# The last round of experts taken out of the loop, its y added to x by products, and the residual stage folded in

## The edit

The last round of the loop stands behind the loop. Its y is not stored: it stays in SBUF (over `hs`), and TensorE multiplies it by a matrix `spread_to`, which holds each token's weight at its slot of the last round, so that the product is what has to be added to x. The plan makes that matrix and an `early_weight`, which is the weight of a token's choice, or zero where its row belongs to the last round. The eight gathers read the rows of all earlier rounds; they are issued once the last round's gate product is done and land in the buffer of the gate weights. First-choice rows are added to x while the last round runs, second-choice rows tile by tile behind the last y, ahead of the spread product of the tile. The stage "moe_residual" is gone: norms, turns and output stores stand in "experts". The order of the gathers is now all first choices, then all second choices. The semaphores that "moe_residual" cleared are cleared in "attn_out".

```diff
+            for c in chip.used:
+                sp.sem_clear(c.sem)
...

...
+        link(dve.tensor_tensor_scan(slot[:, :], chip.ones, chip.ones, 0.0, ALU.mult, ALU.add))
+        link(dve.tensor_tensor(to_slot[:, :], last[:, E - 1:E], last[:, E - 2:E - 1], ALU.max))
+        link(dve.tensor_scalar(to_slot[:, :], to_slot[:, :], -float(P), P + 1.0, ALU.mult, ALU.add))
+        link(dve.tensor_scalar(in_last[:, :], rowf[:, :], to_slot[:, 0:1], None, ALU.add))
+        early = early_weight[:, :, :].rearrange("p n t -> p (n t)")
+        link(dve.tensor_scalar(early, in_last[:, :], 1.0, None, ALU.is_lt))
+        link(dve.tensor_tensor(early, early, weight[:, :, :].rearrange("p n t -> p (n t)"), ALU.mult))
+        for n, half in enumerate((spread, other)):
+            for t in range(TILES):
+                at = n * TILES + t
+                dve.tensor_scalar(half[:, t, :], slot[:, :], in_last[:, at:at + 1], weight[:, n, t:t + 1], ALU.is_equal, ALU.mult
+                                  ).then_inc(*half_spread.inc())
+        dve.wait_ge(*half_spread.at(2 * TILES))
+        dve.tensor_tensor(spread[:, :, :], spread[:, :, :], other[:, :, :], ALU.add).then_inc(*spread_ready.inc())
+
...
+
+    spread_to = st.sb("spread_to", [P, SEQ])
+    spread_turned, spread_moved = st.count("spread_turned"), st.count("spread_moved")
+    last_down, last_y, last_spread = st.count("last_half_summed"), st.count("last_y_ready"), st.count("last_y_spread")
+    last_rows = hs[:, :, :].rearrange("p k n -> p (k n)")
+    fetched, by_token = chip.rows_fetched, wg[:, :, :, :].rearrange("p s k n -> p (s k n)").rearrange("p (a d) -> p a d", d=D)
+    after = wu[:, :, :, :].rearrange("p s k n -> p (s k n)").rearrange("p (a d) -> p a d", d=D)
+    once, table_read = [st.count(f"tile{t}_once") for t in range(TILES)], st.count("gathers_begun")
+    last_banks = [(0, 1), (2, 3), (6, 7), (4, 5)]
+    last_layer = i + 1 == DEPTH
+    norm = TileNorm(chip, st, x, fm, lambda t: once[t].at(4), last_banks, after[:, 0:2, :], after[:, 2, :],
+                    rows=None if last_layer else (mod[:, 1, :], mod[:, 0, :]))
...
-        with sp.Fori(2, n) as p:
+        with sp.Fori(2, n - 1) as p:
             seats = first_two(p)
             sp.wait_ge(*gathered.at(p))
             load_rows(p + 1)
             load("moe_w_down", wd, down_done, down_loaded, p, seats)
+        seats = first_two(n - 1)
+        load("moe_w_down", wd, down_done, down_loaded, n - 1, seats)
+        if last_layer:
+            sp.dma_start(g[:, :], io["norm_rows"][2 * DEPTH:2 * DEPTH + 1, :].to_broadcast([P, D])).then_inc(*gain_loaded.inc(16))
+            for t in range(TILES):
+
+                sp.wait_ge(*norm.normed.at(t + 1))
+                sp.dma_start(out[0, t * P:(t + 1) * P, :], by_token[:, t, :]).then_inc(*stored.inc(16))
+            sp.wait_ge(*stored.at(16 * TILES))
...
-        with pool.Fori(0, rounds_of(pool)) as p:
+        n = rounds_of(pool)
+        with pool.Fori(0, n - 1) as p:
             pool.wait_ge(*yready.at(p + 1))
             pool.dma_start(rows[bass.ds(p * P, P), :], y[:, :]).then_inc(*ystored.inc(16))
             pool.wait_ge(*ystored.at(16 * p + 16))
             pool.sem_inc(yfree.sem, 1)
+
+        pool.wait_ge(*gate_done.at(n + 1))
+        pool.sem_inc(*table_read.inc())
+        for at in range(2 * TILES):
+            pool.indirect_dma_start(out=by_token[:, at, :], out_offset=None, in_=rows,
+                                    in_offset=bass.IndirectOffsetOnAxis(ap=row_of[:, at:at + 1], axis=0)
+                                    ).then_inc(*fetched[at].inc(16))
...
-        def one_round(p, turn_last=False):
+        def one_round(p, first=False, final=False):
...
-            if not turn_last:
+            if not first and not final:
...
+            if first:
+                pe.wait_ge(*spread_ready.at(1))
+                for t in range(TILES):
+                    ins = pe.transpose(B[3][:, t * P:(t + 1) * P], spread[:, t, :], chip.ident)
+                ins.then_inc(*spread_turned.inc())
...
                 ins = side_by_side(B[4 + d], FC, hidT, wd, slice(d * BANK, (d + 1) * BANK))
-            ins.then_inc(*down_done.inc())
-            if turn_last:
+                if final:
+                    ins.then_inc(*last_down.inc())
+            if not final:
+                ins.then_inc(*down_done.inc())
+            if first:
                 turn(p + 1)
         n = rounds_of(pe)
-        one_round(0, turn_last=True)
-        with pe.Fori(1, n) as p:
+        one_round(0, first=True)
+        with pe.Fori(1, n - 1) as p:
             one_round(p)
+        one_round(n - 1, final=True)
+
+        pe.wait_ge(*spread_moved.at(1))
+        for t in range(TILES):
+            for d in range(2):
+
+                pe.wait_ge(*last_y.at(1 if (t, d) == (0, 0) else 2))
+                pe.matmul(B[last_banks[t][d]][:, :], spread_to[:, t * P:(t + 1) * P], last_rows[:, d * BANK:(d + 1) * BANK],
+                          start=True, stop=True).then_inc(*last_spread.inc())
+        if not last_layer:
+            for t in range(TILES):
+                norm.turn(pe, t)

...
-            if fill_last:
+            if first:
+                act.wait_ge(*spread_turned.at(1))
+                act.activation(spread_to[:, :], B[3][:, :], ACT.Copy).then_inc(*spread_moved.inc())
                 act.wait_ge(*up_done.at(p + 2))
...
         n = rounds_of(act)
-        one_round(0, fill_last=True)
-        with act.Fori(1, n) as p:
+        one_round(0, first=True)
+        with act.Fori(1, n - 1) as p:
             one_round(p)
+        one_round(n - 1, final=True)
+        for t in range(TILES):
+            norm.squares(act, t)
+            norm.root(act, t)
+            if t and not last_layer:
+                norm.move(act, t - 1)
+        if not last_layer:
+            norm.move(act, TILES - 1)

...
-        with dve.Fori(0, rounds_of(dve)) as p:
-
+
+        def hide(p):
             dve.wait_ge(*silued.at(p + 1))
             dve.wait_ge(*up_done.at(p + 2))
             dve.tensor_tensor(dealt(hid[:, :], FC), B[1][:, :].rearrange("p (q k) -> p q k", k=FC),
                               act_out[:, :].rearrange("p (q k) -> p q k", k=FC), ALU.mult).then_inc(*hidden.inc())
+        n = rounds_of(dve)
+        with dve.Fori(0, n - 1) as p:
...
+        def add_gathered(choice, t):
+            at = choice * TILES + t
+            dve.wait_ge(*fetched[at].at(16 * (i + 1)))
+            if choice:
+                dve.wait_ge(*once[t].at(1))
+            dve.scalar_tensor_tensor(x[:, t, :], by_token[:, at, :], early_weight[:, choice, t:t + 1], x[:, t, :], ALU.mult, ALU.add
+                                     ).then_inc(*once[t].inc())
+
+        hide(n - 1)
+        for t in range(TILES):
+            add_gathered(0, t)
+        for d in range(2):
+            cols = slice(d * BANK, (d + 1) * BANK)
+            dve.wait_ge(*last_down.at(d + 1))
+            dve.tensor_tensor(last_rows[:, cols], B[4 + d][:, :], gate_row[:, cols], ALU.mult).then_inc(*last_y.inc())
+
+        def add_last(t):
+            add_gathered(1, t)
+            dve.wait_ge(*once[t].at(2))
+            for d in range(2):
+                cols = slice(d * BANK, (d + 1) * BANK)
+                dve.wait_ge(*last_spread.at(2 * t + d + 1))
+                dve.tensor_tensor(x[:, t, cols], x[:, t, cols], B[last_banks[t][d]][:, :], ALU.add).then_inc(*once[t].inc())
+
+        def finish(t):
+            if not last_layer:
+                norm.norm(dve, link, t)
+                return
+            r = norm.ss[:, t:t + 1]
+            dve.wait_ge(*norm.rooted.at(t + 1))
+            link(dve.reciprocal(r, r))
+            if t == 0:
+                dve.wait_ge(*gain_loaded.at(16))
+            dve.scalar_tensor_tensor(by_token[:, t, :], x[:, t, :], r, g[:, :], ALU.mult, ALU.mult).then_inc(*norm.normed.inc())
+        add_last(0)
+        add_last(1)
+        for t in range(TILES):
+            norm.ask(dve, t)
+            if t + 2 < TILES:
+                add_last(t + 2)
+            finish(t)
...
-        used = chip.take_dirty()
...
-        with chip.stage("moe_residual") as st:
-            rows = st.sb("rows", [P, 2 * TILES, D])
```

More of the change, by code:

```diff
@@ L2690, in _, with plan @@
         dve.tensor_tensor(routed[:, :, :], choice[:, 0], choice[:, 1], ALU.add).then_inc(*routed_ready.inc())
-def plan(chip, st, choice, routed, routed_ready, h, hs, first_filled, row_of, rows_placed, counts, counted):
+def plan(chip, st, choice, routed, routed_ready, h, hs, first_filled, row_of, rows_placed, counts, counted, weight, early_weight,
+         spread, spread_ready):
     E = EXPERTS
@@ L2706, in plan @@
     ranked, placed, turned, taken = st.count("ranked"), st.count("placed"), st.count("turned"), st.count("hot_ready")
-    tabled = st.count("tables_done")
+    tabled, half_spread = st.count("tables_done"), st.count("spread_halves")
```

(37 more changed lines are left out.)

## The program it belongs to

```python
def hier_moe(h, ...):
    ...
    e_val, e_sel = lax.top_k(fine, TOP_E)
    gate = (p_top * jax.nn.softmax(e_val, axis=-1)).reshape(-1)
    ...
    def expert_block(args):
        xb, e = args
        return (jax.nn.silu(xb @ w_gate[e]) * (xb @ w_up[e])) @ w_down[e]

    y_rows = lax.map(expert_block, (x_rows, block_expert)).reshape(n_rows, d)
    y_rows = y_rows * row_gate[:, None].astype(y_rows.dtype)
    out = jnp.zeros((n_tok + 1, d), y_rows.dtype).at[row_token].add(y_rows)[:n_tok]
    return out.reshape(bsz, seq, d)
...
        x = x + g2[:, None, :] * hier_moe(h, ...)
    return rmsnorm_2(x, final_norm_g)
```

## The kernel as it stood

| | before |
|---|---|
| time, median of 3 runs (lowest to highest) | 3832.85 us (3825.98 to 3836.42) |
| the profiled execution's own time, and its span | 3834.55 us, 3832.9 us |
| PE busy | 3315.6 us (87%) |
| DVE busy | 1565.0 us (41%) |
| DMA bytes moved | 696.58 MB, mean 182 GB/s |
| 2711 to 2761 us (end of layer 0): PE, DVE busy; DMA share | 17.53, 23.34 us of 50; 0.26 |
| 3788 to 3833 us (end of layer 1): PE, DVE busy; DMA share | 8.20, 17.89 us of 45; 0.43 |

### Its profile

One profiled execution on the slowest core, in us unless ns is written; L12 is line 12 of the kernel. 1 busy time (PEld: TensorE's weight loads), 2 busy tenths in 40 slices (PEclk: granted clock), 3 DMA queues, 4 the chain that ended last, 5 costly groups with the idle time before them and its releaser, 6 DMA issues. The chain is left out here.

```text
span 3832.9 us, 42949 instructions
## 1 busy us (share of the span) xinstructions
PE 3315.6 (87%) x16432; PEld 1591.2 (42%) x16433; DVE 1565.0 (41%) x2979; ACT 705.9 (18%) x1420; POOL 304.2 (8%) x327
## 2 busy tenths in 40 slices
PE   8999898899899999789889877778599878778775
PEld 4454443684445444367344522223243344323221
DVE  2335456564323555666457400000249774100002
ACT  2132303110113330311011100000132352000001
POOL 0001010001000001000100000000117520000000
PEclk9999999999999999899999889999799899899998
DMA  2214462104221236100522499999424412999996
GB/s 92 88 39 147 157 223 63 29 2 151 71 71 39 72 104 195 46 24 2 200 88 84 186 419 428 428 428 369 150 101 152 110 56 82 389 429 423 429 429 275
DMA packets 208617, 696.58 MB, mean 182 GB/s; under 512 B 22760, under 2 KB 106216, under 8 KB 183248
## 3 DMA queue, kind: packets, MB, share of 16 engines
q1 hardware_dynamic: 179088, 589.43, 40.1%
q0 software_dynamic: 29376, 105.05, 7.5%
HBM read 636.14 MB, written 58.28 MB: 181 GB/s over the span
## 5 line engine op out<-in xcount | busy, mean ns | idle before, releaser
L348 PE MATMUL bank<-fm,w 128*128 128x512 f32 (+1 forms) x912 | 399.9, 600 | 13.0 <-DMA w<-in_ab_w_in 6.6
L2891 PE MATMUL bank<-experts_wu,experts_hs 128*64 128x512 f32 x1120 | 275.5, 649 | 71.7 <-DMA experts_wu<-in_moe_w_up 71.7
L348 PE MATMUL bank<-w,fm 128*128 128x512 f32 (+2 forms) x768 | 317.2, 569 | 6.2 <-DMA w<-in_w_in 6.2
L2891 PE MATMUL bank<-experts_wg,experts_hs 128*64 128x512 f32 x1120 | 270.9, 639 | 54.5 <-DMA experts_wg<-in_moe_w_gate 44.9
L2956 DVE TENSOR_TENSOR fm<-bank,fm 128x512 f32<-128x512 f32 x35 | 37.0, 1056 | 650.3 <-PE bank L2891 650.3
L2891 PE MATMUL bank<-experts_wd,fm 128*64 128x512 f32 x1120 | 254.8, 608 | 47.6 <-issue 27.1
L348 PEld LDWEIGHTS bank<-fm,w 128*128 128x128 f32 (+1 forms) x912 | 173.2, 191 | 237.4 <-issue 222.8
L729 PE MATMUL bank<-fm,side_w 128*128 128x512 f32 x512 | 250.9, 615 | 6.7 <-DMA side_w<-in_w_in 5.3
L348 PEld LDWEIGHTS bank<-w,fm 128*128 128x128 f32 x768 | 144.0, 198 | 179.2 <-issue 154.6
L2891 PEld LDWEIGHTS bank<-experts_wu,experts_hs 128*64 128x64 f32 x1120 | 85.4, 148 | 259.7 <-issue 167.1
L2891 PEld LDWEIGHTS bank<-experts_wg,experts_hs 128*64 128x64 f32 x1120 | 94.7, 147 | 226.8 <-issue 223.5
(11 more groups left out here) (488 smaller groups left out, 4613.8 us busy)
## 6 DMA issues: line engine op xcount, KB each, us to landing
experts_wg<-in_moe_w_gate SPq DMA_DIRECT2D x64, 2048.0 KB, 19.5
experts_wu<-in_moe_w_up SPq DMA_DIRECT2D x64, 2048.0 KB, 18.7
experts_wd<-in_moe_w_down SPq DMA_DIRECT2D x64, 2048.0 KB, 19.6
ada_w<-in_ada_w POOLq DMA_DIRECT2D x96, 512.0 KB, 4.8
expert_rows<-fm POOLq DMA_DIRECT2D x35, 512.0 KB, 10.4
fm<-expert_rows SPq DMA_DIRECT2D x33, 512.0 KB, 21.5
w<-in_w_in SPq DMA_DIRECT2D x16, 1024.0 KB, 7.3
side_w<-in_w_in SPq DMA_DIRECT2D x32, 512.0 KB, 3.9
```

What stands on the lines that cost most here:

```text
L348: ins = pe.matmul(bank, lhsT, rhs, start=(n == 0), stop=(n == len(todo) - 1))
L2891: ins = pe.matmul(bank[rows, :], lhs[:, k, rows], weights[:, s, k, cols], start=(k == 0), stop=(k == chunks - 1))
```

## Timing with the edit

Run time went down by 0.8%.

| | before | after |
|---|---|---|
| time, median (lowest to highest), 4 runs each | 3834.64 us (3825.98 to 3840.09) | 3803.76 us (3795.99 to 3812.98) |
| ratio, 95% interval | | 0.992 (0.9896 to 0.9943) |
| profiled execution's own time, span | 3834.55 us, 3832.9 us | 3812.98 us, 3811.1 us |
| DMA bytes moved | 696.58 MB | 694.52 MB |

The kernel became faster by 0.8% (0.57 to 1.04%). Both columns are medians of four runs; the first three of before gave the 3832.85 us from which the forecast counts. The execution that was profiled after the change is the slowest of its four, so its span shows 21.8 us of gain where the medians show 30.9.

What follows compares the result with a forecast made beforehand. The prediction took serial chains at both expert layers' ends, with no engine always busy, as the bound. Gains of 14.2 and 13.2 us, 27.4 less 2 for costs, given as 25.5, from 3832.85 us made 3807 us, range 3797 to 3818.

Steps and rivals of the forecast that it cites:

- The wait for store, boundary and gather goes off the path: Ends of both expert layers: VectorE's wait from y to first add (13.6 us layer 1, 11.4 layer 0) leaves the path.
- the new order of the norms: End of the expert layers: reordering the norms gives back under a microsecond.
- a second wait of 1.19 us: Layer 0's end: 1.19 us after the first add, counted with 11.4 us and half of y as 13.2 us gain.
- Gathers that start when the last round's gate product ends: Layer 1: gathers start at 3780.6, one each 1.28 us; the eighth lands at about 3797, when the down product ends.
- First-choice adds under the down products, half of y too: Last round, VectorE: four adds, 5.1 us, fit under 7 us of down products; half of y, 0.6 us, too.
- The adds behind y as long as before: VectorE behind y: four gathered adds and eight half-row adds, some 0.65 us each, take as long as before.
- The spread matrix costs nothing: Plan of each layer: about 4 us more VectorE work, hidden in 18.3 us idle before the first hidden product.
- Entry of the last round: Each layer's last round, now in code of its own: entering it costs 0 to 2 us per layer.
- The strongest way to the other side: Last round: instruction stalls and gathers taking weight bandwidth, over 15 us per layer together, 3845 us; chance of slower 0.03.

Runs made afterwards that it cites:

- second trace: The changed kernel, unchanged, run again on the chip of other runs: 3808.24 us beside 3833.11 of the kernel before, ratio 0.9937 (0.9914 to 0.9961).

## Review

### Why the prediction was right in its sum, and where steps of it were not

**The main cause.** The kernel is faster by 0.8% because the gathers of the earlier rounds' rows and the first half of the adds now run under the last round, which is possible because the last y stays in SBUF and no gather has to wait for its store. With the gathers alone moved behind the last down product, everything else as changed, the time was that of the kernel before (ratio 1.0008, 0.9989 to 1.0027), where the changed kernel had 0.9937 on the same chip. Behind the last down product the changed kernel took 27.01 us (layer 0) and 21.56 us (layer 1), where before it was 39.96 and 35.69; with late gathers it was 41.29 and 35.00. There the first add of layer 1 did begin 5.07 us after the down product instead of 14.92 before, but the part behind it grew from 20.77 to 29.93 us: the scaling of y and the adds of the product (6.4 us) and waits for gathers and products (3.6 us) came into it. In the changed kernel the adds of the product take the place of the four first-choice adds, which are done by then. The kernel with late gathers also held the scaling of y behind the late adds, so it shows the worth of early gathers in this order of the adds and no other.

**The wait for store, boundary and gather goes off the path: 14.2 us in layer 1, 13.2 in layer 0.** Right in size. Measured from the end of the down product, 14.1 us (15.2 in a second trace) and 12.95 (12.95). In layer 1 of the first trace two small parts were off and cancelled: y was ready 0.5 us later than before, where 0.6 us sooner was forecast, and the new order of the norms gave back 1.1 us, which was called less than one and left out of the sum. In layer 0 a second wait of 1.19 us was counted as a gain of its own; before, the first add came 27.25 us ahead of the next stage's first load, and after, the end of y came 26.27 us ahead of it, so that wait and the norms gave 1.0 us together. The prediction read the wait as one piece, from y to the first add. The runs split it: leaving the last store out of the kernel before took 5.2 and 6.1 us off, and VectorE still waited 7.59 us for boundary and gather in layer 1.

**Gathers that start when the last round's gate product ends.** This step missed. They start 4.7 us (layer 0) and 6.4 us (layer 1) after it, because the table has to hold the y of the round before, and that store took 10.05 us in layer 1 to land beside the last weight load. There the last gather was issued at 3789.76, after the down product had ended, where the forecast had it landed by then. It cost little: y was finished 1.9 us after the down product instead of 0.65, and 2.5 us after it in layer 1 of the kernel with turns added to the wait; in layer 0, and in layer 1 of the second trace, whose down product took 8.78 us, it was 0.7. First-choice rows come first, and each second-choice row lands before its tile's turn.

**First-choice adds under the down products, half of y too.** Right in three of the four layers traced; in layer 1 of the first trace the fourth add ended 0.7 us after the down product and all of y came behind it. What hiding them is worth: with those four adds put behind y, the part behind the down product grew by 4.8 us in layer 0 and 3.7 to 4.8 in layer 1; the forecast had 5.1 of work.

**The adds behind y as long as before.** Right. From y to the end it was 3811.1 - 3791.42 = 19.7 us, from the first add to the end before 3832.9 - 3812.13 = 20.8.

**The spread matrix costs nothing.** Not borne out by the times. In the trace the matrix is ready 15 us before TensorE wants it and nothing waits for it, yet the kernel before with only that work added took 3838.42 us beside 3833.11 (ratio 1.0016, 1.0003 to 1.0029). Where the few microseconds go stays open.

**Entry of the last round, 0 to 2 us per layer for new instructions.** The size was about right, the reason was wrong. The last round's gate product follows the loop without a gap in both layers (2700.77 and 3766.06, where the down product before it ends). What costs, by what the counts show, is the turn (transpose) of the next tokens, which the last round no longer has: TensorE waits idle for the hidden product, and then the down product took 8.76 us at a granted clock of 0.81 in one layer of each trace of the changed kernel, 7.09 us at 1.00 in the other. With eight turns put into that wait it was 7.09 us in both; over all traces it was slow in 6 of 8 layers without a turn there and in none of 8 with one. A slow product cost about 1.6 us in layer 0; in layer 1 it cost 0.6, as y waited for late gathers behind the fast one. The Trainium skill, page "TensorE: Matmul & The Clock Gate", Part 1, says that a monitor sets TensorE's clock by how busy it has been of late; the traces agree in that filling the wait kept the clock at 1.00.

**The sum and the noise.** 25.5 us was forecast (27.4 less 2, which is 25.4), 3807 us. The ends give 25.4 us in the first trace: 27.1 behind the down products, less 1.7 for the slow one. That the two agree so closely is in part luck, as the small misses above cancel. The two timings say 30.9 and 24.9 us. Much of what lies between runs is not the change: round 1 of each layer was turned between 44 and 57 us after the row numbers in kernels of both kinds. Not all of that reaches the end: in the two traces of the changed kernel these stretches differ by 12.6 us together, the spans by 7.0. Where the 5 us above the forecast in the first timing come from is not shown.

**The strongest way to the other side** had stalls on new instructions and starved weights. Neither came: the last up product ran right behind the gate product, and ahead of the down product TensorE was idle for 0.69 us, for ScalarE's copy and not for weights, in both layers.

### What to carry to other kernels

A serial end of store, stage boundary and gather is worth its whole length only if the gather can start earlier; keep the last result on the chip, read the older ones from memory while it is computed, and add the ones that landed first while the last product runs. Without that early start the way over SBUF gained nothing here, as it brings adds of its own. Ask of such a gather what it really waits for, as the store of the last-but-one result may be later than the product that frees its buffer. Work that is left out of an engine's wait as useless can cost clock on the product behind it.

### What the runs showed of the hardware

**The time of the indirect gathers' issue depends on VectorE.** With no add beside them, a gather's issue took GpSimd 0.94 to 1.01 us; beside the adds of two SBUF inputs it took up to 1.98 us. Layer 0 of the changed kernel:

```profile
2716.36 0.94 POOL L2918 DMA_INDIRECT experts_wg<-expert_rows,experts_row_of  x1 [0.30 <-issue]
...
2716.87 1.28 DVE L3059 SCALAR_TENSOR_TENSOR x<-experts_wg,early_weight,x 128x1024 f32<-128x1024 f32 x1 [1.11 <-DMA experts_wg<-expert_rows,experts_row_of]
...
2717.60 1.36 POOL L2918 DMA_INDIRECT experts_wg<-expert_rows,experts_row_of  x1 [0.30 <-issue]
...
2719.01 1.28 DVE L3059 SCALAR_TENSOR_TENSOR x<-experts_wg,early_weight,x 128x1024 f32<-128x1024 f32 x1 [0.86 <-DMA experts_wg<-expert_rows,experts_row_of]
2719.27 1.85 POOL L2918 DMA_INDIRECT experts_wg<-expert_rows,experts_row_of  x1 [0.30 <-issue]
```

The eight issues took 12.2 us here (2712.53 to 2724.72) and 9.75 us with the adds moved behind y (2710.78 to 2720.53). The Trainium skill, page "SBUF — State Buffer", section "SBUF: two separate sides", says that VectorE and GpSimd share one pair of ports, held for a whole instruction, and that a VectorE operation with two SBUF inputs takes it against a GpSimd one that reads SBUF. The traces agree with that: an issue grew by at most 1.04 us, less than one add of 1.28.

**Where the next weights were asked for sooner, the next round came later.** Where round 0's gate product ended early, the next weights were asked for 16.9 to 18.6 us after the row numbers and round 1 was turned at 49.5 to 57.1 us; where they were asked for at 19.4 to 19.9 us, it was turned at 44.3 to 50.4. The scatters of the tokens, which round 1 needs, then share the DMA engines (busy all the time, at 420 to 423 GB/s in four such stretches) with loads that nobody needs yet; that this is the cause is read from sixteen stretches, and no run was made to force it.
